# Differential attention: ScalarE's order of the next head's exponentials and the present head's output

### What does this kernel compute?

```python
def diff_attend(qb, keys, vals, lam):
    s = jnp.einsum('bqhmd,bkhmd->bhmqk', qb, keys).astype(F32) * (DIFF_HD ** -0.5)
    p = jax.nn.softmax(s, axis=-1)
    a = p[:, :, 0] - lam * p[:, :, 1]
    return jnp.einsum('bhqk,bkhe->bqhe', a.astype(vals.dtype), vals)

def diff_out(o, subln, lam_init, w_out):
    B_, T = o.shape[:2]
    y = rmsnorm(o, subln) * (1.0 - lam_init)
    return y.reshape(B_, T, D_MODEL) @ w_out
```

### What does the change do?

In ScalarE's list, the third and fourth exponential of head h+1 move ahead of `leave(h)`. No instruction is added or removed, and the other engines' lists and all semaphores stay as they are.

```diff
                         copy_a(h, (1,))
                         if more:
-                            exps(h + 1, (0, 1))
+                            exps(h + 1, range(4))
                         leave(h)
-                        if more:
-                            exps(h + 1, (2, 3))
                     root(HEADS - 1)
```

### What did one profiled run look like?

The page is one execution under the profiler, slowest core; times in us unless marked ns, Lnnn a source line. Parts: engine busy times, 40 slices in busy tenths (PEclk is TensorE's granted clock), DMA queues, the critical chain, the costliest instruction groups (busy, mean ns, idle before and its releaser), DMA issues.

```text
span 2442.5 us, 33829 instructions
## 1 busy us (share of the span) xinstructions
PE 2322.8 (95%) x13259; PEld 1955.0 (80%) x13259; DVE 1279.1 (52%) x2037; ACT 555.5 (23%) x1393; POOL 185.6 (8%) x252
## 2 busy tenths in 40 slices
PE   6999999999999999899999999999999999879998
PEld 3788899955556888778888998888899968458887
DVE  4377757564545777256765765677646421630001
ACT  3111111222233454341111113111111211531000
POOL 1100000001012332000000000000000000000000
PEclk8999999999999999999999999999999999989999
DMA  8555556522210000124555664354546422024462
GB/s 283 203 174 174 160 145 186 149 83 78 69 52 18 1 1 1 35 86 134 159 165 158 179 175 117 111 182 155 155 126 168 122 87 96 8 69 138 155 176 66
DMA packets 311465, 293.06 MB, mean 120 GB/s; under 512 B 6714, under 2 KB 292020, under 8 KB 311220
## 3 DMA queue, kind: packets, MB, share of 16 engines
q1 hardware_dynamic: 290611, 215.90, 29.7%
q0 software_dynamic: 20736, 75.51, 9.9%
HBM read 290.34 MB, written 1.05 MB: 119 GB/s over the span
## 4 chain that ended last, share of the span: by engine, by line
PE 83%; DMA 8%; DVE 4%; ACT 2%; issue 1%; SPq 0%; POOL 0%; DVEq 0%; POOLq 0%; ACTq 0%
PE bank L754 33%; PE bank L626 13%; PE bank L869 11%; DMA ring<-in_ffn_w_out 7%; PE bank L943 6%; PE bank L969 3%; PE bank L721 2%; PE bank L1267 2%; PE bank L1089 2%; PE bank L1100 1%; PE bank L1028 1%; DMA mring<-in_w_mod 1%; PE bank L1302 1%; PE bank L604 1%; DVE room L2312 1%
## 5 line engine op out<-in xcount | busy, mean ns | idle before, releaser
L754 PE MATMUL bank<-hs,ring 128*128 128x256 f32 x1584 | 376.7, 383 | 1.3 <-ACT hs L1435 1.3
L869 PE MATMUL bank<-big,ring 128*128 128x128 f32 x2904 | 336.5, 277 | 16.1 <-DMA ring<-in_ffn_w_out 15.9
L869 PEld LDWEIGHTS bank<-big,ring 128*128 128x128 f32 x2904 | 331.3, 194 | 19.4 <-DMA ring<-in_ffn_w_out 19.1
L754 PEld LDWEIGHTS bank<-hs,ring 128*128 128x128 f32 x1584 | 301.5, 192 | 48.1 <-issue 6.9
L754 PE MATMUL bank<-room,big 128*128 128x256 f32 x1056 | 252.6, 383 | 0.0
L1884 DVE SCALAR_TENSOR_TENSOR mring<-mring,cond 128x1024 f32<-128x1024 f32 x196 | 240.3, 1280 | 8.2 <-DMA mring<-in_w_mod 8.2
L626 PE MATMUL bank<-hs,ring 128*128 128x512 f32 (+2 forms) x592 | 233.4, 549 | 0.0
L754 PEld LDWEIGHTS bank<-room,big 128*128 128x128 f32 x1056 | 202.1, 192 | 27.3
L626 PEld LDWEIGHTS bank<-hs,ring 128*128 128x128 f32 (+1 forms) x592 | 110.0, 188 | 105.7 <-issue 102.1
L506 POOL DMA_DIRECT2D mring<-in_w_mod x144 | 76.3, 530 | 1099.7 <-DVE mring L1878 502.4
L943 PE MATMUL bank<-hs,ring 128*128 128x256 f32 x704 | 153.6, 382 | 1.6 <-ACT hs L1435 1.6
(11 more groups left out here) (312 smaller groups left out, 3118.6 us busy)
## 6 DMA issues: line engine op xcount, KB each, us to landing
ring<-in_ffn_w_in SPq DMA_DIRECT2D x88, 1024.0 KB, 6.1
ring<-in_ffn_w_out SPq DMA_DIRECT2D x56, 1408.0 KB, 7.2
mring<-in_w_mod POOLq DMA_DIRECT2D x144, 512.0 KB, 4.0
ring<-in_gdn_w_in SPq DMA_DIRECT2D x16, 1024.0 KB, 5.7
ring<-in_diff_w_in SPq DMA_DIRECT2D x12, 1024.0 KB, 5.3
ring<-in_gdn_w_out SPq DMA_DIRECT2D x4, 1024.0 KB, 5.2
ring<-in_diff_w_out SPq DMA_DIRECT2D x4, 1024.0 KB, 5.1
cst<-in_consts SPq DMA_DIRECT2D x1, 1344.0 KB, 10.0
```

The costliest lines, as they stand in the source:

```text
L754: last = mm(bank[:, (g0 + b) % 4, 0:LAT], w[:, k, jj * P:(jj + 1) * P], rhs[:, k, :], start=start and k == 0, stop=(k == KC // 2 - 1), ski ...
L869: last = mm(bank[:, (go + b) % 4, 0:P], w[:, k, :], rhs[:, k, :], start=start and k == 0, stop=(k == FH - 1), skip_group_check=True)
```

### How long did it take before?

| what | value |
|---|---|
| median of three runs | 2441.73 us |
| profiled execution: its own time, its span | 2444.24 us, 2442.5 us |
| busy in the span: PE, DVE, ACT, POOL | 2322.8, 1279.1, 555.5, 185.6 us |
| attention heads, first exponential to last GpSimd product | 2089.5 to 2157.05 us |
| one head in the steady part, from one L1705 to the next | 7.44 us |
| 2108 to 2116 us: PE, DVE, ACT busy, granted clock | 6.32, 6.58, 5.95 us, 1.00 |
| 2148 to 2156 us: PE, DVE, ACT busy, granted clock | 4.96, 0.75, 2.40 us, 0.79 |
| `attend` (L1302, 8 passes) at 2113.24 us, at 2150.15 us | 1.99, 3.61 us |

### Faster or slower?

Run time stayed within half a per cent, down by 0.42%.

The kernel with the change takes 2432.05 us (median of seven runs, 2429.73 to 2436.38) against 2441.73; the ratio is 0.9958, with a 95% interval from 0.9945 to 0.997. That is about 10 us faster, between 7.3 and 13.4 by the interval, and outside the range forecast. The profiled execution's own time is 2435.78 us; its span, 2434.1 us, is 8.4 us shorter than that of the profiled execution before.

The account below looks back on a forecast made before the run. A loop of waits bounds the attention stage; ScalarE's list then sets 3.3 + 2.2 + 1.4 = 6.9 us per head for 7.44, winning 0.54 over seven heads, 3.8 us: 2437.9 us, between 2434.8 and 2441.5.

Parts of the forecast that it names:

- What bounds the stage: Attention stage: no engine full; a loop of waits between ScalarE and VectorE repeats every 7.44 us per head.
- The new loop: ScalarE's own list takes over the pace: 3.3 + 2.2 + 1.4 = 6.9 us per head, winning 0.54.
- The first and the third term: ScalarE's loop: second transposed copy to output copy, 3.3 us; next first copy and inverse root, 1.4 us.
- The second term: ScalarE's loop: output copy through square sum (0.95), transposes (0.54) to next copy (0.69), 2.2 us.
- The ceiling of VectorE's loop: Attention stage: without its 0.88 us wait VectorE's loop could turn in 6.56 us, giving only 6.2 us, 0.25%.
- Seven heads: Attention stage: the 0.54 us is won over seven heads that have a successor, 3.8 us.
- The last head's output and its drain are unchanged: End of the attention stage: the last head's output and drain stay as before, no gain counted there.
- The rival on the slower side: Low clock of the last head's product reaches back over seven heads: 2449 us; slower by over 0.3% given 0.02.

Follow-up runs that it names:

- the second kernel: The new order (all four exponentials ahead of the output) for the last pair of heads alone, otherwise the kernel before; 2438.93 us, ratio 0.9987.

### Why was the prediction wrong?

The prediction said 2437.9 us, 3.8 faster; measured were 2432.05, about 10 faster (ratio 0.9958, 0.9945 to 0.997), an outcome to which it gave a chance of 0.04. The direction was right; the gain a head was put too low, and a gain in the tail was left out. About 7 of the 10 us are ScalarE's order and about 3 TensorE's clock behind the heads. The main cause is the one it named: in the old order two of the next head's exponentials stood behind ScalarE's wait for the present head's output, and VectorE's second mixture waited for them. That is worth 1.00 us a head, 7.44 to 6.44. With none, two, three and four exponentials ahead of the output a head took 8.95, 7.44, 6.78 and 6.44 us.

- **What bounds the stage: right.** No engine was full, and a loop of waits set the pace. The three waits named (ScalarE 1.05 us for the head's output, VectorE 0.88 for the exponentials, ScalarE 0.92 for the second transposes) are gone after the change; in their place ScalarE waits 1.23 us for the first transposes.
- **The new loop: the right loop, each term too large.** The prediction let the pace be set by ScalarE's own list: from the second transposed copy through four exponentials to the output copy 3.3 us, from there through the sum of squares and the transposes to the next first copy 2.2, through the inverse root to the next second copy 1.4, together 6.9 us, so 0.54 won a head. Measured after the change are 3.13 (2105.38 to 2108.51), 1.99 (to 2110.50) and 1.32 (to 2111.82), together 6.44. The chain of waits after the change runs through just these steps. The first and the third term were read from ends and idle times of an engine that had waited; where the next instruction is ready it starts before the last one ends. That made the first 0.2 us too long and the third 0.1. The output copy starts at 2108.51 and lasts 0.49 us, and the square (L1706) behind it starts at 2108.86, 0.14 before that end; the fourth exponential starts at 2107.85, 0.11 before the third's accumulator read ends (2107.75 + 0.21). The Trainium skill, "ScalarE: Activation LUTs", section "What ACT_TABLE_LOAD costs", puts the overlap of back-to-back ACTIVATEs at about 93 ns; the trace agrees, with 90 to 140 ns. The second term was read start to start, but in the kernel before the sum of squares started 0.95 us behind the output copy because TensorE was still at the next scores (L1285; line from the trace before):

```profile
2107.72 1.13 PE L1285 MATMUL bank<-big 64*128 64x512 f32 x4
```

These end at 2108.85, and the sum of squares starts at 2108.78 without a wait. After the change they end at 2109.06, ahead of the sum at 2109.33, which now waits only for the square and comes 0.82 us behind the output copy. The rest of that term's excess is the 0.69 from the transposes to their copy, for 0.64 in the row that the sum names. This step cost 7 x (1.00 - 0.54) = 3.2 us of the forecast.
- **The ceiling of VectorE's loop: too high by 0.09.** It was put at 7.44 - 0.88 = 6.56 us, and the stage's gain at 6.2 at most; by order alone it was 7.05. VectorE's turn after the change is 6.47 us (second mixture at 2108.84, the next at 2115.31): the mixture that had waited 0.88 us now starts 0.08 before the end of the one ahead of it, the same overlap. VectorE so falls 0.03 us further behind ScalarE with each head without yet holding ScalarE up; whether it would in a longer run of heads wasn't tried.
- **Seven heads: right.** Six turns saved 5.89 us and the last pair 1.16 by order (2.78 less 1.62 of clock), together 7.05.
- **"The last head's output and its drain are unchanged": wrong.** It missed the clock. Before, TensorE was busy for 0.66 of 2 us ahead of the last product, and its granted clock fell to 0.51: 3.61 us for a product that takes 1.99 at the full clock, and 29.1 us for the output projection behind it. With the change the clock stays at 1.00 in both profiles taken: 1.99 and 27.5 us, so 3.2 us that the prediction put at nothing. With the new order for all heads but the last pair, the clock fell again (3.39 and 29.2 us) and the kernel was 6.8 us faster; with it for the last pair alone the product took 1.99 us, the projection 28.9, and the kernel was 3.2 us faster. In the old order with TensorE's waits in the last head filled with useless products, the clock stayed at 1.00, the product took 1.99 and the projection 27.5, and the kernel was 2.4 us faster (ratio 0.999, 0.998 to 1.0). The mean granted clock of its ten executions was 0.9814, against 0.9801 in thirteen of the old kernel beside them. So it is TensorE's own sparseness in the old tail that costs the clock there.
- **The rival on the slower side: the right mechanism with the wrong sign.** The forecast feared that the low clock would reach back over the heads; in the denser order it left the tail instead. In the order with no exponential ahead it did reach the heads: three of six turns took 9.44 to 9.78 us instead of 8.95.

The sum by what was measured: 7.05 by order and 3.2 by clock are 10.25 us, and the ratio stands for 10.3. That is closer than one trace can promise: the two profiled spans differ by 8.4 us, as that execution also entered the stage 1.05 us later and ran its first product 0.50 us longer. Open is what lets the clock hold all through the tail of the changed kernel: in its very sparse stretch ahead of the projection (0.18 and 0.28 of 2 us busy) it stayed at 1.00 both times, while behind the same tail and slower heads it fell once, at the start of the projection. Whether the denser heads decide this, or chance from one execution to the next, is not shown: the second kernel has one profile, and its ten executions had a mean clock of 0.979 to 0.982.

### What carries over to other kernels?

Where one engine's list serves two chains, put the work that another engine is waiting for ahead of a wait that nobody is in a hurry to see end; the gain a turn can be read from the waits. When a new loop is summed, take start-to-start distances of instructions that ran back to back, not ends and idle times, and check that no other engine's work sits inside a distance, or the sum comes out too long at each step. And look at the granted clock in the drain of a stage: a wait taken off TensorE's path can also save a half-speed stretch behind it (here 1.62 us in one product and 1.6 in the projection).

### What did the runs show of the hardware?

In the two profiled executions nothing but TensorE's own idle time in the last head separated 3.61 us from 1.99 for the same eight passes: eight useless products in its waits held the granted clock at 1.00 there and through the projection behind it. The fall is not strictly tied to one place: it came at or just ahead of the last product in four orders (3.39 to 3.78 us), and once, with that product at full speed, only at the projection.
